# Expert rows added in DRAM by an accumulating indirect DMA, in place of row stores and final gathers

## The edit

Each expert row is multiplied with its token's routing weight as it leaves PSUM, and GpSimd then adds a block of 128 rows to the residual rows in DRAM, `x2_rows`, with an indirect DMA that has an add as its operation. X2 is stored there tile by tile as it is made. Slots without a token have the weight 0 and add to one of 128 spare rows, which are set to zero at the start. GpSimd waits for each add to be complete before it goes on, so that two adds never touch one row at once. The store of `expert_rows`, the final gathers and the weighing on VectorE are gone; the sums are loaded back in five DMAs into XF, normalised in place and stored. Routing now makes the weight of each slot beside its token: one more multiplication of 752 columns, two of 376, and matmuls with 94 columns in place of 47. YB is now two buffers of whole rows, by the block's parity.

```diff
@@ -141,17 +141,15 @@
         XGT = [at(E5 + 2048 + 1024 * j, 1024).rearrange("p (k n) -> p k n", k=KD) for j in range(2)]
         SG = at(6144, 256)
         HT = [at(6400 + 256 * j, 256).rearrange("p (k n) -> p k n", k=2) for j in range(2)]
-        YB = [at(6912 + 512 * j, 512) for j in range(2)]
+        YB = [at(8192 + 1024 * j, 1024) for j in range(2)]
 
         RA = at(E5 + 4096, 6 * NT * NE)
         NS = 2 * NT
-        BGE = at(E5 + 4096 + 6 * NT * NE, NS * NBLK).rearrange("p (n b) -> p n b", n=NS)
-        BEQ = at(E5 + 3072, NS * NBLK).rearrange("p (n b) -> p n b", n=NS)
+        BLKS = at(E5 + 2048, 2048).rearrange("p (t c) -> p t c", t=2)
+        BGE, BEQ = (BLKS[:, t, 0:NS * NBLK].rearrange("p (n b) -> p n b", n=NS) for t in range(2))
         OHP = at(6144, NS * P).rearrange("p (n q) -> p n q", n=NS)
 
-        NY = 4
-        YG = [[at((0, 2048, 16384, 18432)[j] + 1024 * q, 1024) for q in range(2)] for j in range(NY)]
-        OUT = [at(R2 + 1024 * j, 1024) for j in range(2)]
+        XF = at(8192, 8192).rearrange("p (i n) -> p i n", i=NT)
 
 
         IDENT = sb("ident", P)
...
@@ -211,13 +208,15 @@
         PLACE = sb("place", 2 * NT)
         IDX = sb("idx", NBLK, I32)
         IDXC = [sb(f"idxc{j}", 1, I32) for j in range(2)]
+        IDXS = sb("idxs", 1, I32)
+        WSL, PADR = LG[:, 0:NBLK], LG[:, NBLK:2 * NBLK]
         OVE = sb("ove", 32, I32, parts=1)
 
         ps = [ctx.enter_context(nc.psum_tensor(f"ps{b}", [P, 512], F32)) for b in range(8)]
 
 
         x2n_d = nc.dram_tensor("x2n_rows", [S, D], F32, kind="Internal").ap()
-        y_d = nc.dram_tensor("expert_rows", [NBLK * CAP, D], F32, kind="Internal").ap()
+        x2_d = nc.dram_tensor("x2_rows", [S + P, D], F32, kind="Internal").ap()
 
         x_d = t["x"].rearrange("b (i p) d -> (b i) p d", p=P)
         out_d = t["out"].rearrange("b (i p) d -> (b i) p d", p=P)
...
@@ -272,11 +271,11 @@
         xgt_ps, xgt_act, xgt_dve = sem("xgt_ps"), sem("xgt_act"), sem("xgt_dve")
         gu_ps, sg_ready, h_ready = sem("gu_ps"), sem("sg_ready"), sem("h_ready")
         y_ps, y_act, y_dve = sem("y_ps"), sem("y_act"), sem("y_dve")
-        y_out = [sem(f"y_out{j}") for j in range(2)]
-        yg_in = [sem(f"yg_in{j}") for j in range(NY)]
+        x2_out, added, sidx_ready, adds_done = sem("x2_out"), sem("added"), sem("sidx_ready"), sem("adds_done")
+
+        XF_LOADS = ((x_in[0], 48, 0, 1), (x_in[1], 48, 1, 2), (x_in[2], 32, 2, 4), (xr_in[0], 16 * NT // 2, 4, 6), (xr_in[1], 16 * NT // 2, 6, 8))
         gf_in = sem("gf_in")
-        f_sum, f_rstd, f_ready = sem("f_sum"), sem("f_rstd"), sem("f_ready")
-        out_done = [sem(f"out_done{j}") for j in range(2)]
+        f_rstd, f_ready, out_done = sem("f_rstd"), sem("f_ready"), sem("out_done")
 
 
 
@@ -425,9 +424,8 @@
                 load_x(i)
 
             sp.wait_ge(zero_set, 1)
-            for b in range(NMAIN, NBLK):
-                sp.dma_start(y_d[b * CAP:(b + 1) * CAP, :].rearrange("p (q n) -> p q n", q=2),
-                             ZERO.unsqueeze(1).broadcast_to([P, 2, 512])).then_inc(zero_out, 16)
+            sp.dma_start(x2_d[S:S + P, :].rearrange("p (q n) -> p q n", q=2),
+                         ZERO.unsqueeze(1).broadcast_to([P, 2, 512])).then_inc(zero_out, 16)
 
             sp.wait_ge(proj_ps, NPROJ)
             sp.dma_start(W_UKV, t["w_ukv"][0].rearrange("p (h n) -> p h n", h=H)).then_inc(wu_in, 16)
@@ -461,6 +459,8 @@
             for j, i in enumerate(ORDER):
                 if j + 2 < NT:
                     load_xr(j + 2)
+                sp.wait_ge(x2_ready, j + 1)
+                sp.dma_start(x2_d[i * P:(i + 1) * P, :], X2[:, i, :]).then_inc(x2_out, 16)
                 sp.wait_ge(x2n_ready, j + 1)
                 sp.dma_start(x2n_d[i * P:(i + 1) * P, :], X2N[j]).then_inc(x2n_out, 16)
                 if j == NT - 2:
@@ -476,25 +476,10 @@
             load_expert(1, 1)
             load_expert(3, 3)
 
-            def store(row, done):
-
-                rows = y_d.rearrange("(b p) d -> b p d", p=CAP)[row]
-                sp.wait_ge(y_act, done)
-                sp.dma_start(rows[:, 0:512], YB[0]).then_inc(y_out[0], 16)
-                sp.wait_ge(y_dve, done)
-                sp.dma_start(rows[:, 512:1024], YB[1]).then_inc(y_out[1], 16)
-
-
-            sp.sem_inc(y_out[0], 16)
-            sp.sem_inc(y_out[1], 16)
             with sp.Fori(0, NMAIN // NW - 1) as it:
                 for j in range(NW):
-                    store(it * NW + j, it * NW + (j + 2))
-
                     sp.wait_ge(y_ps, it * NW + (j + 1))
                     load_expert(j, it * NW + (NW + j))
-            for n in range(NMAIN - NW, NMAIN):
-                store(n, n + 2)
 
             sp.wait_ge(ove_ready, 1)
             nover = sp.value_load(OVE[0:1, NOVER:NOVER + 1], min_val=0, max_val=NOVER)
@@ -503,15 +488,17 @@
                 with sp.If(b < nover):
                     sp.wait_ge(y_ps, NMAIN + b)
                     load_expert(0, eid)
-                    store(b + NMAIN, b + (NMAIN + 2))
                 with sp.Else():
                     sp.nop()
 
+            total = sp.snap(nover + (NMAIN + 2))
+            sp.wait_ge(adds_done, total)
+            for rows_in, before, i0, i1 in XF_LOADS:
+                sp.dma_start(XF[:, i0:i1, :], x2_d[i0 * P:i1 * P, :].rearrange("(i p) n -> p i n", p=P)).then_inc(rows_in, 16)
             for i in range(NT):
                 sp.wait_ge(f_ready, i + 1)
-                sp.dma_start(out_d[i], OUT[i % 2]).then_inc(out_done[i % 2], 16)
-            sp.wait_ge(out_done[0], 16 * (NT // 2))
-            sp.wait_ge(out_done[1], 16 * (NT // 2))
+                sp.dma_start(out_d[i], XF[:, i, :]).then_inc(out_done, 16)
+            sp.wait_ge(out_done, 16 * NT)
 
 
         @block.tensor
@@ -870,7 +857,8 @@
 
             for n in range(NS):
                 pe.wait_ge(places_ready, n + 1)
-                ins = pe.matmul(ps[2][:, 0:NBLK], OHP[:, n, :], BEQ[:, n, :], start=(n == 0), stop=(n == NS - 1))
+                ins = pe.matmul(ps[2][:, 0:2 * NBLK].rearrange("p (t b) -> p t b", t=2), OHP[:, n, :],
+                                BLKS[:, :, n * NBLK:(n + 1) * NBLK], start=(n == 0), stop=(n == NS - 1))
             ins.then_inc(ids_ps, 1)
             pe.wait_ge(idx_ready, 1)
 
@@ -1137,7 +1125,7 @@
                 q_evac(i)
                 qt_evac(i - 1)
             qt_evac(NT - 1)
-            act.wait_ge(zero_out, 16 * NOVER)
+            act.wait_ge(zero_out, 16)
             for j in range(4):
                 m, half = j // 2, j % 2
                 act.wait_ge(ym_ps, j + 1)
@@ -1206,7 +1194,7 @@
             act.wait_ge(rt_a, 2)
             act.activation(RB[:, 13 * NT:14 * NT], RB[:, 12 * NT:13 * NT], ACT.Exp).then_inc(rt_b, 1)
 
-            act.wait_ge(idx_ready, 1)
+            act.wait_ge(idx_ready, 2)
 
             def rows_evac(u, done):
                 act.wait_ge(xgt_ps, done)
@@ -1217,35 +1205,37 @@
                 act.wait_ge(h_ready, prior)
                 act.activation(SG, ps[2 + 2 * u][:, 0:2 * P], ACT.Silu).then_inc(sg_ready, 1)
 
-            def y_evac(done):
-                act.wait_ge(y_ps, done)
-                act.activation(YB[0], ps[6][:, :], ACT.Copy).then_inc(y_act, 1)
+            def y_evac(u, n, prior):
+                act.wait_ge(adds_done, prior)
+                act.wait_ge(y_ps, n + 1)
+                act.activation(YB[u][:, 0:512], ps[6][:, :], ACT.Copy, scale=WSL[:, bass.ds(n, 1)]).then_inc(y_act, 1)
 
             act.sem_inc(xgt_act, 1)
             act.sem_inc(y_act, 1)
+            act.wait_ge(x2_out, 16 * NT)
             rows_evac(0, 1)
             with act.Fori(0, NMAIN // NW) as it:
                 for j in range(NW):
                     u = j % 2
                     silu(u, it * (2 * NW) + (2 * j + 1), it * NW + (j + 1))
                     rows_evac(1 - u, it * (2 * NW) + (2 * j + 3))
-                    act.wait_ge(y_out[0], it * (16 * NW) + 16 * (j + 1))
-                    y_evac(it * NW + (j + 1))
+                    y_evac(u, it * NW + j, it * NW + (j + 1))
             act.wait_ge(ove_ready, 1)
             nover = act.value_load(OVE[0:1, NOVER:NOVER + 1], min_val=0, max_val=NOVER)
             with act.Fori(0, NOVER) as b:
                 with act.If(b < nover):
                     rows_evac(0, b * 2 + (2 * NMAIN + 3))
                     silu(0, b * 2 + (2 * NMAIN + 1), b + (NMAIN + 1))
-                    act.wait_ge(y_out[0], b * 16 + 16 * (NMAIN + 1))
-                    y_evac(b + (NMAIN + 1))
+                    y_evac(0, b + NMAIN, b + (NMAIN + 2))
                 with act.Else():
                     act.nop()
 
             exp_and_ln()
             for i in range(NT):
-                act.wait_ge(f_sum, i + 1)
-                link(act.activation(JUNK[:, :], X2[:, i, :], ACT.Square, accum_out=ST1[:, i:i + 1]))
+                for rows_in, before, i0, i1 in XF_LOADS:
+                    if i == i0:
```

(80 more changed lines are left out.)

## The program it belongs to

```python
x = x + concat([y_m, y_r, y_a]) @ w_out            # residual rows, "x2" in the kernel
t = rmsnorm(x, norm2_g)
grp_p = softmax(t @ w_grp + b_grp)                  # 4 groups, the best one is taken
g_val, g_idx = top_k(grp_p, 1)
sel = expert_logits[g_idx]                          # 8 experts of that group
e_val, e_idx = top_k(softmax(sel), 2)
e_w = e_val / sum(e_val) * g_val                    # combine[token, expert]
for wg, wu, wd, c in experts:                       # 32 experts
    h = silu(t @ wg) * (t @ wu)
    y = y + c[:, None] * (h @ wd)
x = x + y
out = rmsnorm(x, final_norm_g)
```

## The kernel as it stood

| what | value |
| --- | --- |
| median of 3 runs | 1152.24 us (1152.12 to 1154.11) |
| the profiled execution: its span, first to last instruction | 1144.0 us |
| PE busy | 1017.3 us (89%) |
| DVE busy | 409.8 us (36%) |
| ACT busy | 318.9 us (28%) |
| POOL busy | 115.5 us (10%) |
| mean granted TensorE clock | 0.948 of full speed |
| DMA moved | 176.64 MB, 154 GB/s over the span |

### Its profile

One profiled execution on the slowest core, in us unless ns is written; L12 is line 12 of the kernel. 1 busy time (PEld: TensorE's weight loads), 2 busy tenths in 40 slices (PEclk: granted clock), 3 DMA queues, 4 the chain that ended last, 5 costly groups with the idle time before them and its releaser, 6 DMA issues.

```text
span 1144.0 us, 14932 instructions
## 1 busy us (share of the span) xinstructions
PE 1017.3 (89%) x5364; PEld 707.1 (62%) x5364; DVE 409.8 (36%) x928; ACT 318.9 (28%) x782; POOL 115.5 (10%) x225
## 2 busy tenths in 40 slices
PE   6999999984988999999998993799999999999930
PEld 3564555442555676666555563688888888878720
DVE  1220121568662564554445427211111111111138
ACT  2222132354553453443333310111111111111123
POOL 1010001021026000000000000101010101010132
PEclk9999999996999999999999995799999999999975
DMA  9407000020000500110011166199999999999357
GB/s 348 116 1 293 1 1 1 0 56 28 1 19 1 202 1 1 37 38 9 29 38 40 52 240 221 47 324 355 346 345 341 341 335 342 335 357 337 125 184 289
DMA packets 115868, 176.64 MB, mean 154 GB/s; under 512 B 14192, under 2 KB 83184, under 8 KB 115824
## 3 DMA queue, kind: packets, MB, share of 16 engines
q1 hardware_dynamic: 108624, 159.28, 40.5%
q0 software_dynamic: 7200, 16.79, 4.0%
HBM read 151.40 MB, written 33.03 MB: 161 GB/s over the span
## 4 chain that ended last, share of the span: by engine, by line
PE 84%; DVE 6%; ACT 3%; DMA 2%; issue 2%; POOL 1%; SPq 1%; DVEq 0%; POOLq 0%; ACTq 0%
PE ps L894 20%; PE ps L547 12%; PE ps L814 10%; PE ps L905 10%; PE ps L520 7%; PE ps L550 7%; PE ps L785 5%; PE ps L760 5%; PE ps L724 1%; PE ps L845 1%; DMA out<-mem 1%; PE ps L624 1%; DMA mem<-in_w_in 1%; PE ps L627 1%; PE ps L598 1%
## 5 line engine op out<-in xcount | busy, mean ns | idle before, releaser
L894 PEld LDWEIGHTS ps<-mem 128*128 128x128 f32 x2048 | 236.2, 194 | 16.0 <-issue 16.0
L894 PE MATMUL ps<-mem 128*128 128x128 f32 x2048 | 236.4, 277 | 0.9 <-DVE mem L1676 0.9
L520 PEld LDWEIGHTS ps<-ident,mem 128*128 128x128 f32 (+1 forms) x848 | 101.0, 143 | 65.8 <-issue 45.4
L520 PE MATMUL ps<-ident,mem 128*128 128x128 f32 (+1 forms) x848 | 117.9, 280 | 25.2 <-DVE mem L1265 7.8
L547 PE MATMUL ps<-mem 128*128 128x512 f32 (+2 forms) x384 | 132.9, 506 | 4.7 <-ACT mem L953 2.5
L814 PE MATMUL ps<-mem 128*128 128x512 f32 x256 | 120.2, 605 | 5.5 <-DVE mem L1520 2.7
L905 PE MATMUL ps<-mem 128*128 128x512 f32 x256 | 115.7, 595 | 0.0
L547 PEld LDWEIGHTS ps<-mem 128*128 128x128 f32 x384 | 73.4, 193 | 58.8 <-issue 51.6
L1154 ACT ACTIVATE mem<-ps,nmx 128x512 f32<-128x512 f32 (+3 forms) x96 | 55.0, 576 | 143.1 <-DVE nmx L1492 82.1
L1681 DVE TENSOR_TENSOR mem<-mem,ps 128x256 f32<-128x256 f32 x32 | 13.5, 421 | 204.0 <-PE ps L894 204.0
L550 PE MATMUL ps<-mem 128*128 128x512 f32 x192 | 83.2, 593 | 0.0
(11 more groups left out here) (297 smaller groups left out, 951.7 us busy)
## 6 DMA issues: line engine op xcount, KB each, us to landing
mem<-in_w_gate SPq DMA_DIRECT2D x32, 1024.0 KB, 7.1
mem<-in_w_up SPq DMA_DIRECT2D x32, 1024.0 KB, 9.6
mem<-in_w_down SPq DMA_DIRECT2D x32, 1024.0 KB, 11.6
expert_rows<-mem SPq DMA_DIRECT2D x64, 256.0 KB, 4.1
mem<-in_x SPq DMA_DIRECT2D x16, 512.0 KB, 4.6
expert_rows<-mem SPq DMA_DIRECT2D x15, 512.0 KB, 5.5
mem<-in_w_in SPq DMA_DIRECT2D x2, 2048.0 KB, 13.5
mem<-in_w_out SPq DMA_DIRECT2D x1, 4096.0 KB, 12.9
```

What stands on the lines that cost most here:

```text
L520: return pe.transpose(out, in_, IDENT[0:n, 0:n])
L894: ins = pe.matmul(ps[2 + 2 * u + g][:, m * P:(m + 1) * P], WGU[w][:, g, k, m * P:(m + 1) * P], XGT[u][:, k, :], start=(k == 0), stop=(k == ...
```

## Expected

TensorE bounds the loop at 11.45 us per expert until GpSimd's gather-and-add chain takes over at 12.5 us. From 1152 us, minus 12 (tail), plus 3 (routing), plus 33 (loop), gives 1176 us, range 1139 to 1230.

## Measured

Slower: a run takes 4.0% more time than it did.

The kernel after takes 1193.96 us (median of 4 runs, 1191.72 to 1195.89) against 1152.18 us for the one before (median of 4, 1150.95 to 1154.11). The ratio is 1.0395, with a 95% interval of 1.0351 to 1.0438: slower by 42 us. The spans of the two profiled executions, 1144.0 and 1191.9 us, lie 47.9 us apart. A span is some 2 us shorter than the time of its own execution. Executions of one kernel fall into two groups some 9 us apart, with a different granted clock well before the expert loop (0.92 or 0.86 from 250 to 400 us), and as the timed ones of the kernel before are of the slower group here and its profiled one is of the faster, differences of under 10 us are read only from the timed ratios or from one stage of the traces.

What follows compares the result with a forecast made beforehand.

Steps and rivals of the forecast that it cites:

- What bounds the loop: Expert loop: TensorE is the bound at 11.45 us per expert; GpSimd's gather-and-add turn exceeds it if the add lands too late.
- The threshold: Expert loop: GpSimd's gather and add fit in 11.45 us only if the add lands within 8.7 us.
- The landing of the add: Expert loop: about 9.8 us beside weight loads, as an add always has 128 rows and must read its destination too.
- The size of the loop's loss: Expert loop: 12.5 us per expert on GpSimd's chain, so 31 times 1.05, or 33 us lost.
- Room on the DMA engines: Expert loop: DMA engines are busy at nine tenths or more throughout, so room for dearer transfers is small.
- The tail: After the last evacuation: 35 in place of 47 us, a gain of 12, as SyncE passes empty overflow blocks during the experts.
- The last add: Tail: the last add takes 10 us, before loading 4 MB, the norm and storing 4 MB at 25 us.
- The longer routing: Routing: the longer routing costs 3 us.
- The other side: Expert loop: an add under 8.7 us keeps 11.45 us per expert, only the tail shows, 1143 us; chance of faster 0.35.

## Afterwards

### Why the loss was forecast rightly and came out larger

**The main cause.** The forecast was 1176 us, a loss of 24 us; the loss was 42. In its expert loop GpSimd issued an add of 128 rows to DRAM, waited until it was complete, and only then issued the next gather. The add took 9.8 us to land (median) and the steps up to its issue 3.1 us or more, and TensorE's next transposes need the gather. So the loop went from TensorE's 11.49 us per expert to 13.50, or 62 us over the loop, of which the tail gave back 15. It was shown by moving the wait, from behind an add to in front of the next one, with the same adds and the same bytes but for one small read at the start: the kernel went from 1.0395 to 0.9951 of the time of the kernel before (1193.96 against 1152.18 us, and 1141.97 against 1145.18 us), and TensorE waited less than 1 us for any DMA in the loop.

**What bounds the loop.** The prediction said that TensorE is the bound at 11.45 us per expert, and that the loop changes hands if the add lands in more than 8.7 us. The bound and the new owner were right. The threshold was a little high: with the rows written plainly, the add left out, they landed in 8.0 us in the median, up to 9.4, and TensorE already waited 11.5 us in all and the loop took 11.95 us per expert. With the 3.11 us that GpSimd needs up to the issue and some 0.5 us between the landing and its next copy, 11.45 us leave an estimated 7.8 us for the landing.

**The landing of the add.** It was put at 9.8 us, and 9.8 us was measured. That the two agree to the tenth is in part luck, as the argument was partly wrong. It held that an add has 128 rows where a gather has 64, and must read its destination as well. The reading and adding does cost, 2.7 us with no weight loads beside it (6.1 against 3.4 us for a plain write of the same rows). The number of rows hardly does: with the empty slots skipped the add landed in 8.7 us, and with the valid rows spread evenly over the 128 in 9.0. The rest of the 9.8 us comes with the weight loads: without them an add lands in 6.1 us. The Trainium skill, page DMA: Bandwidth & Descriptors, section Anatomy of one DMA — SWDGE (gpsimd) path, fits a DMA issued from GpSimd by 2.0 us and its bytes over 436 GB/s; for these 512 KB that is an estimated 3.2 us. The trace agrees for the plain write without weight loads beside it, 3.4 us; the add took 6.1 us there, and 9.8 us beside the weight loads.

**The size of the loop's loss, the step that was mis-sized.** The prediction had 1.05 us per expert, 33 us in all; measured were 2.01 us and 62 us. The chain was summed too short. It took 1.86 us for the gather and 0.85 before the add's issue, 2.71 in all, from one timeline row, and left out the two index copies (0.18 and 0.20 us) and every handover by semaphore. Over the 31 turns of the kernel after, GpSimd took 3.48 us on average from its first copy to the issue of the add, and 10.02 us from there until it moved again. Against 2.71 and 9.8 us these are 24 and 7 us over the loop, about the 29 us that were missing. Of the 24 us, some 12 are the copies and handovers (3.11 in place of 2.71 us in a turn without other waits), and 11.1 us are waits for VectorE in 10 of the turns, which the sum did not have: where a gather lands late, TensorE and VectorE hand over the rows of the next add late. Nor are the turns alike. The 28 beside weight loads took 13.78 us each, the last three, without them, 9.60, 11.38 and 11.45 us, which is TensorE's pace again in the last two. The same loss can be read at TensorE: 41.7 us idle before transposes, and 21.3 us because its matmuls took 376.3 in place of 355.0 us, with a mean granted clock of 0.96 in place of 1.00. The pauses also cost clock, which the prediction did not name. This is a second view of one loss and not a second loss.

**Room on the DMA engines.** The prediction noted that they are busy all through the loop and left little room for dearer transfers. As a limit this was not what acted. In the slower kernel they moved 268 GB/s in the loop, where the one before moved 316; with the wait moved they moved 314 GB/s, the last of an expert's weights landed 16.0 us after its issue, and TensorE still waited less than 1 us. Weights are loaded four experts ahead, so later landings cost next to nothing. What the busy engines did was to make each add longer, by 3.7 us, and that counted only as long as a gather waited for it.

**The tail and the routing.** The tail was forecast to gain 12 us; it went from 47.6 to 32.9 us, a gain of 14.7, by the mechanism named: SyncE goes through its 15 empty overflow blocks during the experts, and the sums are loaded 8 us after the last expert. The last add, put at 10 us, took 6.1, with no weights loaded beside it; what follows it, put at 25 us, took 24.6. The longer routing was put at 3 us. From the scan over the experts' counts to the writing of the indices the trace shows 2.5 us more (20.56 against 18.10 us), but the first expert's matmuls ended at 740.5 against 740.2 us: earlier differences between the two executions made up for most of it.

**The other side.** The strongest way to a faster kernel was an add that lands early, with 1143 us, 9 us less than before, for a loop at 11.45 us and the shorter tail. Adds did not land early; but once they were taken out of the gathers' way the kernel took 0.9951 of the time of the one before (0.992 to 0.9982), which is a gain of 5.6 us on 1152. Its profiled execution has a span 12.5 us shorter than that of the kernel before: the first gather starts at 718.6 us (718.4 before), the loop takes 357.8 us (356.2) and the tail 33.3 us (47.6). So the direction of what is left of the change was judged rightly, and the 9 us lie between the two measures of its size.

### What to carry to other kernels

A DMA that must be complete before the next of its kind should be waited for in front of that next one, and not behind its own issue: here one moved wait was worth 4.4% of the kernel's time, some 51 us, more than the 42 us that the whole change cost. The Trainium skill has, in DMA: Bandwidth & Descriptors, section Rules for kernel authors, the rule for a DMA beside compute to issue it early and "wait on its semaphore late"; the runs here agree, with 13.50 us per expert for the early wait and about 11.5 for the late one. When a chain of one engine is summed against a bound that it nearly meets, count every copy and every handover, from a row of each instruction, and look for the turns in which another engine holds it up: 1.0 us in 13.5 nearly doubled the loss here.

### What the runs showed of the hardware

- An indirect add of 128 rows of 4 KB into DRAM lands in 6.1 us with no weight loads beside it, where the plain write of the same rows lands in 3.4 us. GpSimd is also busy longer at its issue, 1.61 against 1.02 us. Beside loads of 3 MB per 12 to 14 us they land in 9.8 and 8.0 us.
- The landing of that add hardly depends on how many of its 128 rows are within bounds: 9.8 us with all, 8.7 with half of them on average, 9.0 with that half spread evenly.
- TensorE's granted clock fell with its pauses: 0.50 (1.2 GHz) in the 3 us behind a wait of 3.22 us, a mean of 0.93 to 0.97 in the stretches of the loop in which it was idle for 10 to 14% of the time, and 1.00 where it was never idle. The same matmuls of the loop took 376.3 in place of 355.0 us.
